# The differential heads' norm one unit later on VectorE, and the router's logits in the last unit of each query tile

### Which function is being tuned?

```
proj = rms_norm(x) @ w_in
# 4 differential heads (ALiBi bias), softmax over 1024 keys
a      = softmax(q1 k1 + bias) - lam * softmax(q2 k2 + bias)
o_diff = rms_norm(a @ v) * (1 - lam_init)       # one norm per head, 128 channels
# 4 latent heads, 96 channels of q and k, 64 of v
o_mla  = softmax((qn kn + qr kr) * scale) @ v
x = x + concat[o_diff, o_mla, o_pool] @ w_out
# router of the mixture of experts, 36 logits per token
g_logits, e_logits = rms_norm(x) @ wg + bg, rms_norm(x) @ we + be
x = x + experts(...)                            # top-1 group, top-2 experts
```

### What does the change do?

On VectorE the first four operations of the norm go from the end of unit 4 to the end of unit 5, and its last product from the end of unit 5 to the end of unit 6. On TensorE the wait for that product and `route_tile` go from unit 6 to unit 7, ahead of `turn_diff` and behind the first scores of the next tile.

```diff
@@ phase 2, TensorE
                             scores(q, u + 2)
                         if u == 1 and not first:
                             turn_updated(1)
-                        if u == 6:
-                            pe.wait_ge(s.od_ready, odr.next())
-                            if not first:
-                                route_tile()
                         if u == 7:
                             if not last:
                                 pe.wait_ge(s.q_loaded, ql.next())
                                 scores(q_next, 0, 12)
+                            pe.wait_ge(s.od_ready, odr.next())
+                            if not first:
+                                route_tile()
                             turn_diff()
@@ phase 2, VectorE
                         if u == 0 and not first:
                             variance_x()
-                        if u == 4:
+                        if u == 5:
                             norm_diff_start()
-                        if u == 5:
+                        if u == 6:
                             norm_diff_end()
```

### What does the profiler show before the change?

How to read it: one execution, slowest core, us unless ns; L and a number is a source line. 1 busy time by engine, 2 the same in 40 slices (tenths; PEclk the granted TensorE clock), 3 DMA queues, 4 the chain that set the end, 5 groups by cost and what they waited for, 6 DMA issues and landing times.

```text
span 2482.1 us, 35487 instructions
## 1 busy us (share of the span) xinstructions
PE 2202.3 (89%) x12472; PEld 1485.6 (60%) x12472; DVE 1103.0 (44%) x2103; ACT 558.9 (23%) x1034; POOL 344.7 (14%) x243
## 2 busy tenths in 40 slices
PE   6999959999998799999488998699999979999991
PEld 3544525666655688888354554356656648888881
DVE  3454447766665322222134453566666652222223
ACT  1111113443433111111011111243433421111110
POOL 1121133000000111111002121500000001111110
PEclk9999969999999899999799999699999989999996
DMA  5101031211113788887521110421111157888875
GB/s 217 43 38 38 34 144 54 99 52 51 60 58 145 277 324 321 312 326 276 191 102 51 76 59 32 146 86 52 60 58 61 49 202 291 325 310 320 323 248 221
DMA packets 91905, 380.42 MB, mean 153 GB/s; under 512 B 12848, under 2 KB 14000, under 8 KB 73392
## 3 DMA queue, kind: packets, MB, share of 16 engines
q1 hardware_dynamic: 72432, 314.49, 34.3%
q0 software_dynamic: 14784, 43.53, 5.3%
q10 hardware_dynamic: 4608, 21.37, 2.1%
HBM read 324.83 MB, written 62.91 MB: 156 GB/s over the span
## 4 chain that ended last, share of the span: by engine, by line
issue 57%; PE 31%; POOL 7%; DMA 2%; DVE 1%; POOLq 1%; SPq 0%; ACT 0%; DVEq 0%; ACTq 0%
PE PS L911 19%; PE PS L918 9%; POOL st L1635 4%; PE PA L904 1%; PE PB L904 1%; POOL wreg L1657 1%; DMA work<-y_dram 1%; POOL wreg L1646 1%; PE PS L896 1%; POOL put L1658 1%; DMA y_dram<-work 0%; POOLq L502 0%; DMA work<-h_dram,work 0%; DVE wreg L1593 0%; DMA q_dram<-work 0%
## 5 line engine op out<-in xcount | busy, mean ns | idle before, releaser
L1635 POOL TENSOR_TENSOR st<-st,cst 128x4 f32<-128x4 f32 (+3 forms) x80 | 149.8, 1872 | 1381.8 <-DVE st L1392 497.0
L1180 DVE COPY work<-PB 128x512 f32<-128x512 f32 (+1 forms) x250 | 161.3, 645 | 269.6 <-PE PB L690 107.4
L911 PEld LDWEIGHTS PS<-work,wreg 128*128 128x128 f32 x2176 | 252.8, 195 | 18.6 <-issue 18.6
L911 PE MATMUL PS<-work,wreg 128*128 128x96 f32 x2176 | 252.4, 278 | 1.8 <-DVE work L1180 1.8
L646 PE MATMUL PS<-wreg 128*128 128x512 f32 (+2 forms) x640 | 241.2, 530 | 2.4 <-ACT wreg L987 2.4
L911 PEld LDWEIGHTS PS<-work,qreg 128*128 128x128 f32 x1920 | 219.1, 192 | 15.2 <-issue 15.2
L827 PE MATMUL PS<-wreg,work 128*128 128x512 f32 x512 | 227.5, 598 | 0.7
L911 PE MATMUL PS<-work,qreg 128*128 128x96 f32 x1920 | 218.4, 275 | 0.0
L1364 DVE CUSTOM_DVE_ANT_0 work<-PS,wreg 128x1024 f32<-128x1024 f32 x128 | 152.5, 1220 | 99.3 <-PE PS L753 97.6
L1055 ACT ACTIVATE work<-work,mn 128x1024 f32<-128x1024 f32 x128 | 146.8, 1147 | 201.5 <-DVE mn L1364 199.7
L1579 DVE TENSOR_TENSOR work<-work,PS 128x192 f32<-128x192 f32 x64 | 22.7, 354 | 367.8 <-PE PS L911 367.8
(11 more groups left out here) (192 smaller groups left out, 2809.8 us busy)
## 6 DMA issues: line engine op xcount, KB each, us to landing
wreg<-in_w_gate SPq DMA_DIRECT2D x34, 1024.0 KB, 4.9
wreg<-in_w_up SPq DMA_DIRECT2D x34, 1024.0 KB, 7.8
wreg<-in_w_down SPq DMA_DIRECT2D x34, 1024.0 KB, 10.3
qreg<-in_w_gate SPq DMA_DIRECT2D x30, 1024.0 KB, 4.9
qreg<-in_w_up SPq DMA_DIRECT2D x30, 1024.0 KB, 7.8
qreg<-in_w_down SPq DMA_DIRECT2D x30, 1024.0 KB, 10.5
out<-work SPq DMA_DIRECT2D x32, 512.0 KB, 2.6
wreg<-in_alibi SPq DMA_DIRECT2D x16, 1024.0 KB, 5.6
```

Of the source, the lines that this page charges most:

```text
L911: t = pe.matmul(bank[:, f, :], w[:, k * FF + f * P:k * FF + (f + 1) * P], gT[:, k, :], start=(k == 0), stop=(k == KD - 1))
L1180: t = dve.tensor_copy(dst, src)
L1635: pool.tensor_tensor(st[:, 2, c0:c0 + w], st[:, 1, c0:c0 + w], cst[:, K_NH:K_NH + w], ALU.pow).then_inc(s.rstd_ready, 1)
```

### What were the times without the change?

| | |
|---|---|
| median of the runs | 2482.52 us |
| the profiled execution | 2483.97 us |
| its span | 2482.1 us |
| TensorE busy over the span | 2202.3 us (89%) |
| VectorE busy over the span | 1103.0 us (44%) |
| TensorE / VectorE / ScalarE busy in 458 to 506 us | 46.39 / 31.52 / 19.83 us |
| granted clock of TensorE in that stretch | 1.00 |
| unit 6's two sets of transposes, start of the first (L766) | 508.33 us |
| unit 7's, start of the first (L766) | 510.97 us |
| scores for the next tile (L753), start | 511.96 us |
| `turn_diff` (L809), start | 513.89 us |

### What was predicted before the run?

The prediction took TensorE to set the pace in the attention phase. Its terms, 12 x 1.65 + 2 x 0.8 = 21.4 us over the kernel before (2482.5 us), gave 2504 us, range 2495 to 2509.

### Did it help?

New time over old: 1.0118, so slower.

The changed kernel takes 2511.12 us (median of 4 runs, 2508.91 to 2517.41) against 2482.41 us (median of 4 runs of the kernel before, 2480.45 to 2486.16): ratio 1.0118, 95% interval 1.0095 to 1.0141. That is 28.7 us more; the two profiled executions differ by 29.0 us in span. The forecast was 2504 us with a range of 2495 to 2509: the side is right, the time lies 2 us outside.

What follows compares the result with a forecast made beforehand.

Steps and rivals of the forecast that it cites:

- The gain that does not last: Attention tile: unit 5's value product starts about 1.1 us sooner, yet head 7's scaled probabilities still come at about 510.6.
- The cost per tile: TensorE, attention tiles: everything behind the moved router's products comes 1.65 us later in 12 tiles, 0.8 us in two last tiles.
- First tiles unchanged: First tiles of the layers' attention: they have no router products, so no change in time.
- at the full granted clock: Attention phase: TensorE sets the pace, busy 46.39 of 48 us per tile at full granted clock.

### Why the direction was right and the time just outside

**The main cause.** The router's eight products (1.87 us per tile) were taken out of a wait that TensorE has anyway, between unit 6's and unit 7's transposes, and put where it has none. Moving them alone makes every inner tile 1.56 us longer, 53.3 to 54.9 us (measured from one copy of the latent heads' output to the next), which is the changed kernel's tile; moving the norm alone leaves it at 53.4. Over 12 tiles, and 0.62 us in each of two last tiles, that is 20.0 of the 29.0 us between the profiled executions. Another 4.7 us are three more stretches of half clock of TensorE in these tiles. The last 4.3 us lie outside them, and no run shows that they belong to the change: ahead of the first such copy the changed kernel took 411.05 us, and 405.92 with the router's products alone, which does the same work there; behind the last it took 474.5 us, and 471.4 with sixteen idle products added ahead of each layer's attention, with the same code behind that copy.

**The gain that does not last: right.** I held that the value product of unit 5 would start about 1.1 us sooner and that head 7's scaled probabilities would come no sooner. The product starts 1.07 us sooner; the scaling starts at the same moment of the tile, within 0.01 us. The 2.26 us of norm on VectorE left one copy's way only to stand in head 7's. With the square and the sum cut from 0.69 to 0.19 us each, TensorE's wait fell from 2.38 to 1.38 us and the tile by the same 1.0 us.

**The cost per tile: right, a little large.** I took 1.65 us per tile and 0.8 us for a last one, 21.4 us in all. The tiles show 1.56 and 0.62, 20.0 us; unit 7's transposes started 0.24 us sooner, where I had 0.2.

**First tiles unchanged: right.** From unit 5's transposes to the copy of the latent output the first tile of layer 0 took 17.31 us before and 17.19 after.

**The step that failed: "at the full granted clock".** I read the clock in one stretch of 48 us (458 to 506), which had 1.00, and counted with it for the whole phase. I also called these 48 us a tile, which is 53.4 us long. The sum had no term for half clock. But the kernel before had 4 stretches in its 14 tile lengths, each 3.4 us at a granted clock of 0.50, worth about 1.6 us and begun within 0.4 us of the end of a wait of TensorE. The changed kernel had 7: 4.7 us more. With the 20.0 us of longer tiles that is 24.7 us, which alone would still lie inside the range (it ended 26.5 us above the kernel before); the 4.3 us outside the tiles, for which the sum had no term either, and whose cause stays open, carried the time out of it. The stretches differ from what lies around them by the clock, 0.50 against 1.00 in the trace, and by the time of the work in them: scores in 3.65 against 1.99 us, the value product in 3.62 against 1.97.

**How much of the clock's part belongs to the change** is less sure than its size. With the same undisturbed tile and 16 products of no use ahead of each layer's first scores, the tiles held 13 stretches and not 7. With the router's products alone there were 3, at the same undisturbed tile. With the norm alone there were 12, and the kernel took 2497.9 us and not 2483.8, though its undisturbed tile is that of the kernel before. With the square and the sum of the norm cut short there was none. So the tile order fixes +20 us, and a further part goes with the number of stretches, which changed also where the undisturbed tile did not: in the tiles, against the kernel before, -1.6 us with the router's products alone and +12.8 with the norm alone. What decides whether a wait is followed by half clock stays open: a wait of 0.78 us had it in one kernel, and 1.38 us in no tile of another's profiled execution.

### What carries over to other kernels?

Work of the bound engine that fills its wait is free only there (here 1.87 us of products, moved out of it, cost 1.56 us a tile): before moving it, find what the engine waits for next, and check that that comes sooner too. An operation moved back in a queue leaves one consumer's way and enters the next one's (here one product came 1.07 us sooner, and the next scaling at the same moment, within 0.01 us); follow it to the next thing the bound engine needs. When TensorE has short repeated waits (here 0.67 to 2.38 us, with 2 to 13 half-clock stretches in 14 tile lengths in seven profiled executions, and none in an eighth), read the granted clock over the whole phase, compare undisturbed tiles, and give the total a wider range than the sum of the operations. Count half clock as time only where TensorE sets the pace: between the attention phases the product of span and missing clock rose by 4.5 us, and the time by 0.8.

### What did the runs show that I had not expected?

- Half clock behind waits of 0.78 us, and once of 0.67: eight products took 3.69 us where they take 1.99 (the norm moved alone), in 11 of 14 tile lengths, one of them with a double stretch (the one behind 0.67 us).
- Sixteen added products at the start of each layer's attention made the changed kernel 21 us slower (2532.46 against 2511.12 us), without a change in the undisturbed tile of 54.97 us. About half of that is the products themselves and the later first tiles (4.3 and 6.2 us in the profiled execution), as they took 5.4 and 6.8 us, 3.35 and 6.15 of them at a granted clock of 0.50, where I had allowed 1.8; six more half-clock stretches in the tiles came on top.
- Cutting 1.0 us per tile off VectorE's queue gave back 26.5 us, 13.7 of them by shorter tiles and most of the rest by clock: none of its tiles held half clock in the profiled execution.
- With one more signal between two dependent VectorE operations their starts lay 0.83 us apart in all 16 tiles (510.09 to 510.92 in one, the norm moved alone), against 0.71 to 0.72 us in the changed kernel.
